# Gated recurrences: scores of the coarse levels by quadrant, of the fine levels in blocks of 32

## What was changed

The products of level 0 are made for the one quadrant in which they belong, those of level 1 for its two blocks, both into one PSUM bank; ScalarE copies them into a score tile that GpSimd cleared once. The levels 2 to 6 and the diagonal are made as 16 products of 32x32, four blocks of each head, and merged in a 128x128 tile with masks of 128 columns (32 columns, broadcast over the heads). ScalarE then copies that tile's four row blocks to their places in the score tile. The masks that are loaded shrink from 14 x 128 to 352 columns, the banks go around with ten uses a step instead of eleven, and the exponential for the carried part is started after the last weighing.

```diff
@@ hgrn_vector @@
-                if 2 <= i:
+                if 4 <= i:
                     l = i - 2
-                    mask = lv[:, (7 * d + l) * P:(7 * d + l + 1) * P] if l < 7 else ident
-                    mask4 = mask.unsqueeze(1).to_broadcast([P, 4, P])
-                    b = hgrn_bank(d, 11 * step + l)
+                    o_ = (5 * d + l - 2) * 32 if l < 7 else 320
+                    mask4 = lv[:, o_:o_ + 32].unsqueeze(1).to_broadcast([P, 4, 32])
+                    b = level_bank(d, step, l)[:, 0:P]
                     dve.wait_ge(*R["scored"](8 * step + l))
-                    if l == 0:
+                    if l == 2:
                         dve.wait_ge(*lv_in(0))
-                        ins = dve.tensor_tensor(h4(A_), h4(b), mask4, ALU.mult)
+                        if step:
+                            dve.wait_ge(*R["assembled"](step - 1))
+                        ins = dve.tensor_tensor(h4(near_), h4(b), mask4, ALU.mult)
                     else:
-                        dve.wait_ge(*R["gathered"](8 * step + l - 1))
-                        ins = dve.copy_predicated(h4(A_), mask4.bitcast(U32), h4(b))
+                        dve.wait_ge(*R["gathered"](6 * step + l - 3))
+                        ins = dve.copy_predicated(h4(near_), mask4.bitcast(U32), h4(b))
@@ hgrn_scalar @@
+        def place_far(step):
+            b = h4(level_bank(d, step, 0))
+            act.wait_ge(*R["scored"](8 * step + 1))
+            if step:
+                act.wait_ge(*R["o_made"](step - 1))
+            else:
+                act.wait_ge(*cleared(d))
+            for at, n in ((0, 64), (0, 32), (64, 32)):
+                s_, t_ = slice(at + n * ks, at + n * ks + n), slice(at + n * qs, at + n * qs + n)
+                ins = act.copy(h4(A_)[s_, :, t_], b[s_, :, t_])
+            ins.then_inc(R["placed"].sem, 1)
...
+                if i == 3:
+                    place_far(step)
...
             if step:
-                act.wait_ge(*R["gathered"](8 * step + 7))
+                act.wait_ge(*R["weighed"](7 * step + 6))
                 act.activation(ee, cum, ACT.Exp).then_inc(R["grow_exp"].sem, 1)
+            act.wait_ge(*R["gathered"](6 * step + 5))
+            for i in range(4):
+                sl = slice(32 * i, 32 * i + 32)
+                ins = act.copy(h4(A_)[sl, :, sl], h4(near_blocks[d])[sl, :, :])
+            ins.then_inc(R["assembled"].sem, 1)
@@ hgrn_tensor @@
-                    if l > 2:
-                        pe.wait_ge(*R["gathered"](8 * step + l - 3))
-                    elif step:
-                        pe.wait_ge(*R[("o_taken", "t_taken", "s_taken")[l]](step - 1))
+                    if l > 4:
+                        pe.wait_ge(*R["gathered"](6 * step + l - 5))
+                    elif l == 4:
+                        pe.wait_ge(*R["placed"](step))
+                    elif step and l != 1:
+                        pe.wait_ge(*R[("o_taken", "", "t_taken", "s_taken")[l]](step - 1))
...
-                    b = h4(hgrn_bank(d, 11 * step + l))
-                    for h in range(4):
-                        last = mm(b[:, h, :], h4(kl)[:, h, :], h4(ql)[:, h, :], True, True)
+                    b = level_bank(d, step, l)
+                    if l < 2:
+                        n = 64 >> l
+                        for at in range(0, P, 2 * n):
+                            s_, t_ = slice(at + n * ks, at + n * ks + n), slice(at + n * qs, at + n * qs + n)
+                            for h in range(4):
+                                last = mm(h4(b)[s_, h, t_], h4(kl)[:, h, s_], h4(ql)[:, h, t_], True, True)
+                    else:
+                        for h in range(4):
+                            for j in range(4):
+                                sl = slice(32 * j, 32 * j + 32)
+                                last = mm(b[sl, 32 * h:32 * h + 32], h4(kl)[:, h, sl], h4(ql)[:, h, sl], True, True)
                     last.then_inc(R["scored"].sem, 1)
...
-            pe.wait_ge(*R["gathered"](8 * step + 7))
+            pe.wait_ge(*R["assembled"](step))
@@ hgrn_gpsimd @@
+        for d in range(2):
+            pool.memset(hgrn_tiles[d][5], 0.0).then_inc(cleared.sem, 1)
```

More of the change, by code:

```diff
@@ L26 @@
 C_LEV = 1492
-C_SWA = C_LEV + 15 * 128
+C_SWA = C_LEV + 11 * 32
 C_DL = C_SWA + 1024
@@ L62, in constants @@
         c[32 * q:32 * q + 16, C_SUM:C_SUM + 16] = np.eye(16)
[L63 to L68, removed]
+    near, t32 = i[:, None] % 32, np.arange(32)[None]
+    for n, b in enumerate((16, 8, 4, 2, 1)):
+        for d, (even, odd) in enumerate(((near, t32), (t32, near))):
+            o = C_LEV + (5 * d + n) * 32
+            c[:, o:o + 32] = (near // (2 * b) == t32 // (2 * b)) & (even // b % 2 == 0) & (odd // b % 2 == 1)
+    c[:, C_LEV + 320:C_LEV + 352] = near == t32
     for q in range(2):
@@ L748, in program @@
     V = chunked(room("V", 2048, 6144), 4)
-    lv = room("levels", 14 * P, 8192)
+    lv = room("levels", 352, 8192)
     small_top[0] = 8
@@ L762, in project_a_gpsimd @@
     def project_a_gpsimd():
-        pool.dma_start(lv, I["consts"][:, C_LEV:C_LEV + 14 * P]).then_inc(lv_in.sem, 16)
+        pool.dma_start(lv, I["consts"][:, C_LEV:C_LEV + 352]).then_inc(lv_in.sem, 16)
         pool.dma_start(lbr[0:24, :], I["hgrn_lb_logits"].rearrange("a d (h k) -> (a d h) k", k=P)).then_inc(lbr_in.sem, 16)
@@ L865, in program @@
     hgrn_tiles = [[room("hgrn", 512, 13568 + 4096 * d + 512 * i) for i in range(8)] for d in range(2)]
+    near_blocks = [room("near_blocks", P, 21760 + P * d) for d in range(2)]
     small_top[0] = keep_small
     ets = [small(4), small(4)]
+    cleared = S.new("cleared", "pool")
     recur = []
@@ L871, in program @@
             ("dve", ("forget", "key", "summed", "diff", "weighed", "gathered", "grown", "o_taken", "left", "keyed", "s_taken")),
-            ("act", ("logged", "end_exp", "exped", "grow_exp", "left_exp", "t_taken")),
+            ("act", ("logged", "end_exp", "exped", "grow_exp", "left_exp", "t_taken", "placed", "assembled")),
             ("pe", ("scored", "o_made", "t_made", "s_made"))) for n in names})
@@ L882, in halves, with level_bank @@
         return (1, 0) if d == 0 else (0, 1)
+    def level_bank(d, step, l):
+        return hgrn_bank(d, 10 * step + max(l - 1, 0))
     def level_view(a, l):
@@ L893, in hgrn_vector @@
         kt_, cum, ee, kk, qq, A_, tA, Sf = hgrn_tiles[d]
+        near_ = near_blocks[d]
         S_, et, FX, R = h4(Sf), ets[d], (FF, FB)[d], recur[d]
@@ L956, in hgrn_vector @@
             yield
-            b = hgrn_bank(d, 11 * step + 8)
+            b = hgrn_bank(d, 10 * step + 7)
             dve.wait_ge(*R["o_made"](step))
@@ L973, in hgrn_vector @@
             yield
-            b = hgrn_bank(d, 11 * step + 10)
+            b = hgrn_bank(d, 10 * step + 9)
             dve.wait_ge(*R["s_made"](step))
@@ L988, in hgrn_scalar @@
         end = 127 if d == 0 else 0
+        qs, ks = halves(d)
+        def place_far(step):
[9 more added lines that the diff above has]
+            ins.then_inc(R["placed"].sem, 1)
         for step, c in enumerate(chunk_order(d)):
@@ L1015, in hgrn_scalar @@
             act.wait_ge(*R["t_made"](step))
-            act.copy(tA, hgrn_bank(d, 11 * step + 9)).then_inc(R["t_taken"].sem, 1)
+            act.copy(tA, hgrn_bank(d, 10 * step + 8)).then_inc(R["t_taken"].sem, 1)
             yield
@@ L1038, in hgrn_tensor @@
                         kl, ql = kt_, Qf
-                    b = h4(hgrn_bank(d, 11 * step + l))
-                    for h in range(4):
-                        last = mm(b[:, h, :], h4(kl)[:, h, :], h4(ql)[:, h, :], True, True)
+                    b = level_bank(d, step, l)
[10 more added lines that the diff above has]
+                                last = mm(b[sl, 32 * h:32 * h + 32], h4(kl)[:, h, sl], h4(ql)[:, h, sl], True, True)
                     last.then_inc(R["scored"].sem, 1)
                 yield
-            b = h4(hgrn_bank(d, 11 * step + 8))
-            pe.wait_ge(*R["gathered"](8 * step + 7))
+            b = h4(hgrn_bank(d, 10 * step + 7))
+            pe.wait_ge(*R["assembled"](step))
             if step:
@@ L1055, in hgrn_tensor @@
                 return
-            b = h4(hgrn_bank(d, 11 * step + 9))
+            b = h4(hgrn_bank(d, 10 * step + 8))
             pe.wait_ge(*R["keyed"](step))
@@ L1061, in hgrn_tensor @@
             yield
-            b = h4(hgrn_bank(d, 11 * step + 10))
+            b = h4(hgrn_bank(d, 10 * step + 9))
             pe.wait_ge(*R["t_taken"](step))
@@ L1087, in program @@
         S.retire(28, R["diff"], R["weighed"], R["exped"])
-        S.retire(32, R["gathered"], R["scored"])
+        S.retire(24, R["gathered"])
+        S.retire(32, R["scored"])
+        S.retire(4, R["placed"], R["assembled"])
         S.retire(3, R["grown"], R["left"], R["keyed"], R["s_taken"], R["grow_exp"], R["left_exp"], R["t_taken"],
@@ L1134, in program @@
         meet(eng)
+    S.retire(2, cleared)
```

## What the kernel has to compute

```python
def hgrn2_scan(q, k, v, logf, s0):
    ...
    cum = jnp.cumsum(lf, axis=2)
    total = cum[:, :, -1]
    diff = cum[:, :, :, None] - cum[:, :, None, :]
    decay = jnp.exp(jnp.where(tri[:, :, None, None], diff, -jnp.inf))
    scores = jnp.einsum('bnthk,bntshk,bnshk->bnhts', qc, decay, kc)
    o_intra = jnp.einsum('bnhts,bnshv->bnthv', scores, vc)
    q_in = qc * jnp.exp(cum)
    k_out = kc * jnp.exp(total[:, :, None] - cum)
    def step(state, inp):
        q_n, k_n, v_n, tot_n = inp
        o_n = jnp.einsum('bthk,bhkv->bthv', q_n, state)
        state = state * jnp.exp(tot_n)[..., None] + jnp.einsum('bshk,bshv->bhkv', k_n, v_n)
        return state, o_n
```

## Baseline

| | before |
|---|---|
| median of 3 runs | 3156.13 us (3151.3 to 3163.28) |
| the profiled execution's own time | 3155.31 us |
| its span | 3153.9 us |
| PE busy | 2535.0 us, 80% |
| DVE busy | 1238.2 us, 39% |
| ACT busy | 880.7 us, 28% |
| DMA queue 1 (weights) | 753.88 MB, 62.0% of 16 engines |
| chain that ended last | PE 59%, DMA 24%, DVE 10%, ACT 3% |
| recurrence, in the span | about 145 to 368 us |
| scores' matmul records there (448 + 64) | 512, for 256 products in the program |

### One profiled run, no edit

How to read it: one execution, slowest core, us unless ns; L and a number is a source line. 1 busy time by engine, 2 the same in 40 slices (tenths; PEclk the granted TensorE clock), 3 DMA queues, 4 the chain that set the end, 5 groups by cost and what they waited for, 6 DMA issues and landing times.

```text
span 3153.9 us, 27811 instructions
## 1 busy us (share of the span) xinstructions
PE 2535.0 (80%) x11133; PEld 1463.4 (46%) x11133; DVE 1238.2 (39%) x2062; ACT 880.7 (28%) x1352; POOL 106.9 (3%) x175
## 2 busy tenths in 40 slices
PE   5988596869999996978587777769788997777786
PEld 4744474658888884544222222234474443222222
DVE  2376737469999996244200000032472012000001
ACT  3322323358878875132100000032031002000000
POOL 1011110010000001000100000000000000000000
PEclk8999798879999998988799989979889998999998
DMA  9399460169999995400699999842102433999997
GB/s 343 128 353 386 142 238 27 55 241 393 395 393 387 397 383 188 166 27 27 241 397 404 399 399 403 357 171 80 40 1 85 160 132 136 409 409 409 409 409 283
DMA packets 246923, 820.03 MB, mean 260 GB/s; under 512 B 11075, under 2 KB 11241, under 8 KB 246528
## 3 DMA queue, kind: packets, MB, share of 16 engines
q1 hardware_dynamic: 226688, 753.88, 62.0%
q0 software_dynamic: 14512, 46.28, 4.2%
q10 hardware_dynamic: 5584, 17.98, 1.5%
HBM read 780.20 MB, written 37.90 MB: 259 GB/s over the span
## 4 chain that ended last, share of the span: by engine, by line
PE 59%; DMA 24%; DVE 10%; ACT 3%; issue 2%; SPq 1%; POOL 0%; DVEq 0%; PEldq 0%; ACTq 0%; POOLq 0%
PE PS L245 56%; DMA ring<-in_moe_w_up 9%; DMA ring<-in_w_e_down 6%; DMA ring<-in_w_e_up 3%; DMA ring<-in_moe_w_gate 2%; DMA ring<-in_w_e_gate 2%; PE PS L1744 1%; DMA ring<-in_moe_w_down 1%; SPq L374 1%; DMA ring<-in_ada_w 1%; PE PS L550 1%; PE PS L2295 1%; DVE hgrn L935 0%; DVE SM L2349 0%; DVE SM L1353 0%
## 5 line engine op out<-in xcount | busy, mean ns | idle before, releaser
L410 DVE TENSOR_TENSOR cut<-ring,cut 128x1024 fp32r<-128x1024 f32 x424 | 501.5, 1220 | 181.9 <-ACT cut L402 170.8
L402 ACT CAST cut<-ring 128x1024 fp32r<-128x1024 f32 x424 | 438.3, 1054 | 266.3 <-PE PS L245 240.1
L245 PE MATMUL PS<-cut,xeT 128*128 128x512 f32 x1536 | 366.2, 395 | 3.2 <-DVE cut L410 3.2
L245 PEld LDWEIGHTS PS<-cut,xeT 128*128 128x128 f32 x1536 | 286.9, 189 | 68.1 <-DVE cut L410 6.3
L245 PE MATMUL PS<-ring,hidT 128*64 128x512 f32 (+1 forms) x1024 | 244.2, 628 | 72.2 <-DMA ring<-in_w_e_down 38.5
L245 PE MATMUL PS<-ring,xeT 128*64 128x512 f32 x1024 | 237.4, 609 | 74.5 <-DMA ring<-in_moe_w_up 41.0
L245 PE MATMUL PS<-ring,XE 128*32 128x512 f32 x1008 | 228.8, 604 | 67.4 <-DMA ring<-in_w_e_up 44.5
L245 PE MATMUL PS<-HT,ring 128*128 128x512 f32 (+2 forms) x576 | 206.4, 526 | 1.2 <-DVE HT L523 1.2
L245 PEld LDWEIGHTS PS<-ring,xeT 128*64 128x64 f32 x1024 | 75.8, 140 | 234.9 <-issue 172.6
L245 PE MATMUL PS<-cut,hidT 128*128 128x512 f32 x768 | 178.5, 392 | 4.5 <-DVE hidT L1753 4.5
L245 PEld LDWEIGHTS PS<-ring,hidT 128*64 128x64 f32 (+1 forms) x1024 | 72.5, 129 | 230.6 <-issue 177.0
(11 more groups left out here) (532 smaller groups left out, 2597.5 us busy)
## 6 DMA issues: line engine op xcount, KB each, us to landing
ring<-in_moe_w_gate SPq DMA_DIRECT2D x64, 2048.0 KB, 12.2
ring<-in_moe_w_up SPq DMA_DIRECT2D x64, 2048.0 KB, 11.9
ring<-in_moe_w_down SPq DMA_DIRECT2D x64, 2048.0 KB, 11.9
ring<-in_w_e_up SPq DMA_DIRECT2D x32, 2048.0 KB, 18.5
ring<-in_w_e_down SPq DMA_DIRECT2D x32, 2048.0 KB, 20.4
ring<-in_w_e_gate SPq DMA_DIRECT2D x31, 2048.0 KB, 18.4
ring<-in_ada_w SPq DMA_DIRECT2D x24, 2048.0 KB, 12.9
ring<-in_w_in SPq DMA_DIRECT2D x13, 2048.0 KB, 7.7
```

What stands on the lines that cost most here:

```text
L245: return pe.matmul(o, l, r, start=start, stop=stop, **kw)
L402: act.copy(self.bufs[i % len(self.bufs)][0], w).then_inc(self.high.sem, 1)
L410: dve.tensor_tensor(low, w, high.bitcast(F32), ALU.subtract).then_inc(self.low.sem, 1)
```

## On the chip

The kernel needs nearly the same time, 0.25% less.

The changed kernel takes 3147.16 us (median of 13, 3144.05 to 3156.33) against 3155.99 us (median of 13, 3150.45 to 3163.55). The ratio is 0.9975, with a 95% interval of 0.9964 to 0.9986: 8.8 us less.

A forecast was written before the change was run, and what follows sets the result against it. It took the weight stream at 386 GB/s to bound the first three chunk steps and VectorE the fourth. Gains of 1 and 6 us gave 3156 - 7 = 3149 us, range 3132 to 3170 us.

The forecast's parts named there:

- The total: Whole kernel: 6 us saved in the fourth chunk step plus 1 us in the first three, 3156 - 7 = 3149 us.
- The fourth step saves 6 us: Last chunk step, where the rest waits for VectorE: 2 x 3.7 us saved, about 1.5 us given back, 6 us gained.
- The VectorE term: VectorE merges per chunk and direction: eight on 512 columns become six on 128, 5.8 against 2.1 us, 3.7 us saved.
- assembly: ScalarE's four assembling copies per chunk and direction, at most 1.7 us; about 1.5 us given back in the fourth step.
- The first three steps are held by weights, so 1 us there: First three chunk steps: modulation weights at 386 GB/s with a full DMA share set the time, so only 1 us gained.
- TensorE's long stretch doesn't shrink and may grow: TensorE's 26.99 us stretch in the chain of waits: no shorter, perhaps longer, with 32 records for six levels instead of 8.
- a level costs 0.9 to 1.8 us: TensorE's small products and weight loads for one level of scores: 0.9 to 1.8 us, against about 0.98 us before.
- The way to the other side: TensorE's narrow products at 2.2 us a level add 44 us, about 25 seen: 3175 us; slower by over 0.5%: chance 0.21.

## Looking back

### Why the prediction was right in its total, and which steps of it were not

**The main cause.** VectorE's merges became narrow: 0.297 us on 128 columns instead of 0.727 on 512. In the last of the four steps, where the weights are through and VectorE sets the pace, this is the gain: 46.5 us became 41.8, and with the six merges made 512 wide again, all else left as in the changed kernel, 46.2. In the first three steps TensorE and VectorE together gained 12.3 us when the modulation weights were halved in both kernels (177.0 against 164.7 us); with whole weights 3.4 us of it were left (177.4 against 174.0). The rest became a wait for weights, 16.3 us of TensorE's time instead of 2.7. Together that is 8.1 us in the traces and 8.8 us in the medians. The wide merges gave back 5.5 of the 8.1 us in the trace, and 4.3 us of the 8.8 by the medians or about 7 by the ratios.

**The total.** A gain of 7 us was forecast, 6 in the last step and 1 in the first three, and 8.8 us were measured. That it came so near is in part luck: the last step gave less than forecast and the first three gave more, and the reason given for the 1 us was wrong for the kernel before.

**The fourth step saves 6 us.** It saved 4.7. The VectorE term was near: 39.7 us busy before, 32.4 after, 7.3 us less, where 2 x 3.7 were forecast. What came back was 2.6 us, not the 1.5 put down for assembly. It came back at the end of the step: from the last weighing of queries and keys to the last output the chain of waits took 9.1 us before and 10.8 after. In it stand the four assembling copies of 0.29 to 0.30 us, 1.2 us in a row; a stop of TensorE of 1.65 us, which ended 1.4 us after a packet of instructions had landed; and the last 32 records, which took 5.28 us where the kernel before, at a granted clock of 1.00 (2.4 GHz), needed 3.82. In the kernel after, TensorE was busy 15.0 of 31.2 us between 326.0 and 357.2 at a granted clock of 0.51, thus at 1.2 GHz nearly throughout, so the first 14 of the 32 records ran at that; in the kernel before the clock was back at 1.00 from 343.8 on. These come to more than the 1.7 us between the two chains, since shorter products and a shorter merge ahead of them save some. The other 0.8 us were lost earlier in the step and weren't followed. The kernel after, in stretches, and then the kernel before:

```profile
345.00:349.40 4.40, 2.68 (x128) 2.09 (x121) 4.40 (x14) 2.17 (x5) 0.00 (x0) 0.50 0.00 0
349.40:354.10 4.70, 1.82 (x96) 1.58 (x96) 1.83 (x6) 1.17 (x4) 0.00 (x0) 0.50 0.03 7
354.10:359.50 5.40, 5.27 (x32) 5.08 (x32) 1.41 (x3) 1.72 (x6) 0.00 (x0) 0.71 0.00 0
```

```profile
359.60:364.00 4.40, 2.92 (x24) 2.75 (x25) 3.89 (x7) 1.26 (x2) 0.00 (x0) 1.00 0.00 0
364.00:367.90 3.90, 3.81 (x32) 3.62 (x32) 1.41 (x3) 0.00 (x0) 0.00 (x0) 1.00 0.00 0
```

**The first three steps are held by weights, so 1 us there.** This step failed for the kernel before. A full DMA share (1.05) was read as the limit, though TensorE's products waited only 2.7 us for weights and the chain of waits went through TensorE, for 26.99 us in one piece. With the weights halved the kernel before took 177.0 us for these steps instead of 177.4: nothing was held. The engines and the DMA engines, with a share of 1.00 over these steps, were about level. The statement came true for the changed kernel, where half the weights save 9.3 us. The gain was 3.4 us, above the 1 us forecast: the engines' gain counted until the weights took over, 8.0 us ahead at the end of the second step, of which the third lost 4.4.

**TensorE's long stretch doesn't shrink and may grow; a level costs 0.9 to 1.8 us.** This failed too. The 32 small records that stand for a level in the changed kernel took 0.66 us at a granted clock of 0.50, and 64 in a row 0.79 us at 1.00, against about 1 us for the eight wide ones of a level, and TensorE's busy time in the recurrence fell from 176.2 to 142.6 us.

**The way to the other side, small products that issue at 2.2 us a level and make the kernel 3175 us.** It didn't happen at this number, but its danger is real. With each small product doubled the kernel took 3201.12 us, 54 us above the changed kernel (51 by the ratios), though TensorE was no busier (175.9 us) than in the kernel before; with one long product added for each level instead, and TensorE busy 191.6 us, it took 3166.57 us, 19.4 us above (17.7 by the ratios). What costs is how fast the instructions are used up: TensorE stopped with no semaphore to release it for 46.6 us in the first, 9.9 us in the changed kernel, and never in the second, though that had somewhat more instructions than the changed kernel. That the supply of instructions is what is awaited rests on the 127 records between stops, on the packets of the instruction queue, one of which landed 1.2 to 1.5 us before the end of every one of the 22 and the six stops, and on the stops' disappearance; no run changed the supply itself.

Of the changed kernel's 9.9 us of stops, 6.1 us (3.13, 1.28 and 1.65) stand in its chain of waits; what it would gain without them stays open, as the weights may take a part of it. And the moved exponential, the two removed coarse merges and TensorE's smaller products weren't tried alone: with the wide merges 0.3 us of the fourth step's gain and 2.3 us of the first three steps' (175.0 us instead of 177.4) remain for them and for all else. How the 12.3 us divide between TensorE and VectorE is open too.

### What to carry to other kernels

A full DMA share beside few waits for DMA isn't yet a limit: look who waits for whom, and expect the share to become the limit as soon as the engines gain. A saving on VectorE is seen whole only in the stretch where it is the pacer, and a stretch in which TensorE gets less work may pay some of it back by a lower clock. When products are cut into small ones, count instructions as well as columns, and set them against the time in which the engine runs through them.

### What the runs showed of the hardware

- Products of 128x32 by 32 columns, on four column groups side by side, go through TensorE at 12 ns a record (64 records in 0.79 us at a granted clock of 1.00) and 15 ns a record (127 in 1.94 us at 0.50), so halving the clock costs them less than it costs wide ones: 64 in a row took 1.08 us at 0.50, 37% more than at 1.00, while pairs of 128x128 records rose from 0.39 to 0.64 us, 64% more.
- In these traces TensorE's instructions come in packets of 16,384 bytes, one for about 256 instructions (127 matmul records with their weight loads between two stops), and TensorE goes on 1.2 to 1.5 us after one has landed. When it runs through a block in some 1.9 us, it then stops for 1.4 to 2.2 us with DMA all but idle; while weights stream at 386 GB/s it stopped for 3.4 us after a block. The Trainium skill, page "Runtime: NRT & Kernel Launch", section "Instruction fetch mechanics", states refills in blocks of 16 KiB, 256 instructions; the trace agrees with 127 records and 16,384 bytes a packet. It also states that the cost of crossing such a boundary is mostly hidden. In the kernel before and in the one with the long products no stop showed; with the small products doubled 46.6 us did, so for dense small products the measurement decides against that.
- The granted clock averaged 0.63 in the fourth step of the changed kernel, where TensorE was busy 19.8 of 41.8 us in short bursts, and 0.85 in the kernel before with 26.4 of 46.5 us.
